# Feature columns become broadcast rows: one PE transpose each and a trip through memory, in place of eight PE products and two ACT copies

## The chip, the cores and the metric

The kernel runs on one core of one Trainium2 chip. The metric is device time in microseconds (us) of one execution; the time given for a kernel is the median of three runs. The engines go by short names: PE (TensorE, matmuls; PEld its weight loads), DVE (VectorE), ACT (ScalarE), POOL (GpSimd, here only an issuer of transfers), SP (SyncE, which issues the weight loads).

## The reference, cut to what matters

Two transformer blocks of two layers each run one after the other on x of shape [256, 1024], all in float32. The second block is conditioned: a vector `c` of 1024 numbers gives shifts, scales and gates, one number per feature.

```python
def second_block(x, c, rel_bias, w_mod, b_mod, norm_mix, norm_mlp, w_pool, pool_scale,
              w_qkv, w_o, w_up, w_down, norm_final):
    c_act = jax.nn.silu(c)
    for i in range(DEPTH):
        mod = c_act @ w_mod[i] + b_mod[i]
        sh1, sc1, g1, sh2, sc2, g2 = jnp.split(mod, 6, axis=-1)
        h = modulate(rmsnorm(x, norm_mix[i]), sh1, sc1)
        if i % N_MIXERS == 0:
            y = pool_mixer(h, w_pool[i // N_MIXERS], pool_scale[i // N_MIXERS])
        else:
            y = moba_attention(h, w_qkv[i // N_MIXERS], w_o[i // N_MIXERS], rel_bias)
        x = x + g1[:, None, :] * y
        h = modulate(rmsnorm(x, norm_mlp[i]), sh2, sc2)
        x = x + g2[:, None, :] * squared_relu_mlp(h, w_up[i], w_down[i])
    return rmsnorm(x, norm_final)
```

Five vectors of 1024 features are needed as rows, the same on all 128 partitions: `c_act` (the conditioning, multiplied with every row of `w_mod`), and the four gates (g1 and g2 of both layers; the first g1 is multiplied with the scale of the pooling mixer and called the pooling gate).

## The kernel before, in words

The stages follow one another: even mixer of the first block (0 to 176 us of the trace), MLP 0 (to 361), diff mixer (to 492), MLP 1 (to 671), pooling mixer (to 711), MLP 2 (to 890), MoBA attention (to 1026), MLP 3 (to 1205), the last norm. Nothing schedules itself: each engine has its own program, written out in order, and semaphores order the engines among each other.

Weights come as a stream of 1 MB chunks (`raw`, a ring of four, loaded by SP). ACT rounds each chunk to `whi`, DVE takes the rest `wlo`, and PE runs three float32r products for one (line 1229). In an MLP, `up(s)` makes 256 hidden features and `down(s - 2)` multiplies those of two rounds ago into four PSUM banks (4 to 7), so a round is one `up` and one `down`. ACT and DVE split the hidden features into `hh` and `hl`. Beside this, in MLP 0, 1 and 2, DVE multiplies the 16 chunks of `w_mod` (loaded by POOL into two places, `stage`, refilled when `st_done` says that a place was read) with the row of `c_act` in the tile `cb` (`mod_rows`, line 791), which gives `mod`.

In this layout a vector of 1024 features is a tile of 128 partitions by 8 columns (`cact`, `gpool`, `mod[:, 40:48]` and so on). The row form is made by two functions. `spread_col` (line 1311) is on PE: for each of the 8 columns one product of the column, repeated 128 times, with the identity, into two banks. `spread_copy` (line 523) is on ACT: two copies of 128x512 from these banks to `cb` or to `gateb` (a part of the tile `vo`). Places of the five: `cact` at the start of MLP 0, `gpool` between MLP 1 and the pooling mixer, `mod[:, 40:48]` at the start of MLP 2, `mod[:, 64:72]` at the start of the MoBA attention, `mod[:, 88:96]` at the start of MLP 3. In three MLPs PE then waits for ACT's copies (`spread_out`) ahead of `down(0)`, since the banks 6 and 7 are wanted; between MLP 1 and the pooling mixer it waits for them ahead of the transposes of `norm(5, t)`, which write banks 2 to 5.

The users of the rows are DVE's `mod_rows` (line 791) and `residual` (line 747, `work` from a bank and the gate).

Of the kernel before, what the change touches and what calls it, by code (L numbers as in the profile page):

```python
# [138 lines left out]
def build(nc, a):  # L139
# [3 lines left out]
    with ctx:  # L143
# [40 lines left out]
        hT = sb("hT", [128, 2, 30])  # L184
        gb = sb("gb", [16, 384])
        kcm = sb("kcm", [128, 30])
        cst = sb("cst", [128, 6, NT * 8])
        msq = sb("msq", [128, NT, 8])
        bank = [ctx.enter_context(nc.psum_tensor(f"bank{i}", [128, 512], fp32)) for i in range(8)]
        gdram = nc.dram_tensor("bias_rows", [16, 128 * 512], fp32, kind="Internal").ap()  # L190

        one = one_t[:, :]
        ident = con[:, C_ID:C_ID + 128]
# [57 lines left out]
        st_done = [sem(f"st_done{j}") for j in range(2)]  # L251
        col_ready, spread, spread_out = sem("col_ready"), sem("spread"), sem("spread_out")
        mod_ready = sem("mod_ready")
# [117 lines left out]
        def _(pool):  # L371
# [4 lines left out]
            for i, kv in enumerate((0, 0, 1)):  # L376
                pool.dma_start(w2[:, :, 64 * i:64 * i + 64],
                               a["cmp_w2"][kv].rearrange("(f p) n -> p f n", p=128)).then_inc(in_w2, 16)

            pool.wait_ge(e_add, 1)  # L380
            pool.wait_ge(ul_ready, ul_no(1, 0))
# [6 lines left out]
            pool.dma_start(qk[64:128, KA, :], qk[0:64, KA, :]).then_inc(ki_in, 16)  # L388
            pool.dma_start(qk[0:64, KI, :], qk[64:128, KI, :]).then_inc(ki_in, 16)

            pool.wait_ge(bias_sb, 1)
            for m in range(3):

                if m == 0:
                    pool.wait_ge(plain_used, NPLAIN)
                elif m == 1:

                    for h in range(16):
                        pool.wait_ge(used, DIFF + h)
                        pool.dma_start(bass.AP(gdram.tensor, 128 * 512 * h, [[512, 1], [512, 128], [1, 384]]),  # L400
                                       gb[h:h + 1, :].unsqueeze(1).to_broadcast([1, 128, 384])).then_inc(bias_out, 16)
                    pool.wait_ge(used, LAST_OF[3] + 1)
                else:
                    pool.wait_ge(used, LAST_OF[6] + 1)
                if m == 1:
                    pool.dma_start(fing, a["fin_g"].partition_broadcast(128)).then_inc(in_fin, 16)
                for i in range(16):
                    g = 16 * m + i
                    if g >= 2:
                        pool.wait_ge(st_done[g % 2], g // 2)  # L410
                    pool.dma_start(stage[g % 2], a["w_mod"][g]).then_inc(st_loaded[g % 2], 16)
# [3 lines left out]
            for h in range(16):  # L415
                if h >= 8:
                    pool.wait_ge(s_max["b"], h - 7)
                pool.dma_start(hank[:, h % 8, :], bass.AP(gdram.tensor, 128 * 512 * h + 127, [[511, 128], [1, T]]))\
                    .then_inc(h_in[h % 8], 16)
            pool.wait_ge(used, LAST_OF[8] + 1)  # L420
            pool.dma_start(fing, a["fin_g2"].partition_broadcast(128)).then_inc(in_fin, 16)

        @block.scalar
        def _(act):
# [43 lines left out]
            def mlp(l):  # L468
                m0 = MLPS[l]
                for t in range(NT):  # L470
# [7 lines left out]
                    nc.scalar.activation(work[:, 2 + t, :], work[:, t, :], ACT.Square).then_inc(tm_sq, 1)  # L478
                    if t == 0 and l != 1:
                        spread_copy((0, 1, 2, 4)[l], cb if l == 0 else gateb, 6)  # L480
                hi_upto(m0 + 4)
# [40 lines left out]

            def spread_copy(k, dst, b0):
                act.wait_ge(spread, k + 1)
                for j in range(2):
                    nc.scalar.activation(dst[:, 512 * j:512 * j + 512], bank[b0 + j][:, :], ACT.Copy).then_inc(spread_out, 1)

# [30 lines left out]
            for i, q in E_UNITS:  # L558
                if (i, q) in E_SWAP:
# [7 lines left out]
                    else:  # L567
                        nc.scalar.activation(qk[:, b0:b0 + 2, :], b, ACT.Copy).then_inc(e_add, 1)
                if (i, q) in E_INDEX:
                    for h in (2 * E_INDEX[i, q], 2 * E_INDEX[i, q] + 1):  # L570
                        act.wait_ge(e_is, h + 1)
                        nc.scalar.activation(rel[h], bank[3 + h % 2][:, 0:384], ACT.Relu).then_inc(e_ir, 1)
# [91 lines left out]
            for t in range(NT):  # L664
                deviation(4, (t,))
                deviation(5, (t,))
            spread_copy(1, gateb, 2)
            act.wait_ge(mod_ready, 1)
# [17 lines left out]
            for i, q in QUARTERS:  # L686
                if (i, q) in ((1, 3), (9, 3)):
                    value_copy(i // 8, 0, 2, MOBA + i, b_v)
                elif (i, q) in ((2, 0), (10, 0)):
                    value_copy(i // 8, 1, 2, MOBA + i - 1, b_v)  # L690
                    if i == 2:
                        spread_copy(3, cb, 6)
                if q == 0 and 1 <= i <= 12 and MIXER[i - 1][0] == "f":
# [20 lines left out]
        def _(dve):  # L714
# [69 lines left out]
            def mlp(l):  # L784
# [16 lines left out]
                if l == 0:  # L801
                    dve.wait_ge(spread_out, 2)
                for s in range(2, 16):
# [382 lines left out]
            mod_vectors(1)  # L1186
            dve.wait_ge(spread_out, 4)
            residual(6, halves=(0,), gate=gateb)
# [6 lines left out]
            mlp(2)  # L1195
            dve.wait_ge(spread_out, 6)
            add_and_norm(7, gateb)
# [3 lines left out]
            for i, q in QUARTERS:  # L1201
# [6 lines left out]
                lo_beside(MOBA, i, q)  # L1208
            dve.wait_ge(spread_out, 8)
            add_and_norm(8, cb)  # L1210
            lo_upto(MLP3 + 3)
            mlp(3)
            dve.wait_ge(spread_out, 10)
            dve.wait_ge(in_fin, 32)
# [6 lines left out]
        def _(pe):  # L1221
# [88 lines left out]

            def spread_col(col, b0):

                for b in range(KB):
                    ins = mm(bank[b0 + b // 4][:, 128 * (b % 4):128 * (b % 4) + 128],
                             col[:, b:b + 1].to_broadcast([128, 128]), ident, start=True, stop=True)
                ins.then_inc(spread, 1)

            def mlp(l, turns):
# [52 lines left out]
                first(0, 1)  # L1371
                if l == 0:
                    pe.wait_ge(col_ready, 2)
                    spread_col(cact, 6)
                elif l == 2:
                    pe.wait_ge(mod_ready, 2)
                    spread_col(mod[:, 40:48], 6)
                elif l == 3:
                    pe.wait_ge(mod_ready, 3)
                    spread_col(mod[:, 88:96], 6)  # L1380
                first(1, 1)
                up(2)
                if l != 1:
                    pe.wait_ge(spread_out, (2, 0, 6, 10)[l])
                down(0)
# [271 lines left out]
            for i in range(2, 14):  # L1657
                steps = even_steps(i)
                if E_CMP <= i < E_CMP + 4:
                    if i == E_CMP:  # L1660
                        pe.wait_ge(blk_ready, 1)
                        pe.wait_ge(bias_sb, 1)
                    elif i == E_CMP + 2:
# [11 lines left out]
                if i == E_CC:  # L1675
                    pe.wait_ge(in_misc, 64)
                    mm(bank[6][0:16, 0:384], relb, hot, start=True, stop=True).then_inc(bias_T, 1)
            for c in range(4):
                even_back(c, even_steps(E_OUT + c))
# [54 lines left out]
            mlp(1, False)  # L1734
            pe.wait_ge(mod_ready, 1)
            spread_col(gpool, 2)
            pe.wait_ge(spread_out, 4)
            for t in range(NT):
# [18 lines left out]
            for i, (kind, j, k) in enumerate(MIXER):  # L1757
                if i == 0:
                    both_halves(MOBA, 7)
                    pe.wait_ge(mod_ready, 3)  # L1760
                    spread_col(mod[:, 64:72], 6)
                elif kind == "v" and j == 1:
# [136 lines left out]
```

## Time and profile before

| what | value |
|---|---|
| median of 3 runs | 1220.47 us (1219.09 to 1221.52) |
| the profiled execution, its own time | 1216.48 us |
| its span, first to last instruction | 1214.6 us |
| mean granted TensorE clock | 0.985 |
| PE busy | 1136.2 us, 94% |
| DVE busy | 812.5 us, 67% |
| ACT busy | 598.5 us, 49% |

The span is the part of the execution that the trace shows; 1.9 us lie around it. All starts below are counted from the start of the span. The granted clock is a share of 2.4 GHz, of which 0.5 is 1.2 GHz. Busy shares are means over stages of different kinds: what a change is worth is read in its stage.

### The profile page before, as it was taken

The page shows a single profiled execution, that of the slowest core. Times are in us where ns is not written, and L with a number is a line of the kernel's source. Part 1 is how long each engine was busy: PE and PEld are TensorE (multiplying, and loading weights), DVE is VectorE, ACT ScalarE, POOL GpSimd, SP SyncE. Part 2 cuts the span into 40 slices and gives each one's busy share as a digit, 9 for nine tenths or more (in the row PEclk, how much of TensorE's full clock was granted, in tenths as well). Part 3 has the DMA queues.
Part 4 walks back from the last instruction along what each step waited for, and adds up shares of the span by engine and source line. Part 5 has one row for each costly group of instructions (what it writes and reads, how often), then busy time and mean ns, then how long its engine had stood idle before and what let it go on. Part 6 is the DMA issues. An engine that isn't in the chain of part 4 may idle for free.

```text
span 1214.6 us, 17892 instructions
## 1 busy us (share of the span) xinstructions
PE 1136.2 (94%) x7264; PEld 986.2 (81%) x7264; DVE 812.5 (67%) x1342; ACT 598.5 (49%) x930; POOL 53.3 (4%) x103
## 2 busy tenths in 40 slices
PE   5898999999999999999999569999999998999997
PEld 5756559999988787899998469999979886999996
DVE  5669357877776666787777659776775556655554
ACT  6345356443446575644434545344455655543442
POOL 1100000000000000000000000000010000000000
PEclk9999999999999999999999789999999999999999
DMA  8513057977758998797776038877636433654530
GB/s 306 172 71 142 36 193 292 351 272 279 298 156 136 179 142 130 289 380 284 271 285 222 21 139 328 318 269 297 247 117 212 153 140 121 213 203 174 190 122 35
DMA packets 36274, 248.57 MB, mean 205 GB/s; under 512 B 4560, under 2 KB 4704, under 8 KB 7520
## 3 DMA queue, kind: packets, MB, share of 16 engines
q1 hardware_dynamic: 26640, 189.73, 41.9%
q0 software_dynamic: 9552, 57.69, 18.3%
q8 instruction: 58, 0.95, 0.3%
q14 instruction: 24, 0.20, 0.1%
HBM read 242.55 MB, written 4.19 MB: 203 GB/s over the span
## 4 chain that ended last, share of the span: by engine, by line
PE 83%; DVE 10%; ACT 4%; issue 2%; DMA 1%; SPq 0%; DVEq 0%; ACTq 0%
PE bank L1229 71%; PE bank L1647 2%; PE bank L1411 2%; PE bank L1436 2%; DVE wlo L729 1%; PE bank L1474 1%; DVE x L749 1%; ACT vo L446 1%; DVE wlo L840 1%; DVE work L747 1%; PE bank L1307 1%; DVE ul L776 1%; PE bank L1630 1%; DMA raw<-in_stream 1%; PE bank L1711 1%
## 5 line engine op out<-in xcount | busy, mean ns | idle before, releaser
L729 DVE TENSOR_TENSOR wlo<-raw,whi 128x2048 fp32r<-128x2048 f32 (+2 forms) x143 | 324.5, 2274 | 108.2 <-ACT whi L436 108.1
L1229 PE MATMUL bank<-uh,whi 128*128 128x256 f32 x1272 | 367.4, 289 | 0.0
L1229 PE MATMUL bank<-ul,whi 128*128 128x256 f32 x1272 | 359.7, 283 | 0.0
L1229 PE MATMUL bank<-uh,wlo 128*128 128x256 f32 x1272 | 359.7, 283 | 0.0
L436 ACT ACTIVATE whi<-raw 128x2048 fp32r<-128x2048 f32 (+2 forms) x143 | 270.6, 1897 | 1.8 <-DMA raw<-in_stream 1.8
L1229 PEld LDWEIGHTS bank<-uh,whi 128*128 128x128 f32 x1272 | 243.5, 191 | 9.2 <-issue 6.7
L1229 PEld LDWEIGHTS bank<-ul,whi 128*128 128x128 f32 x1272 | 243.6, 192 | 4.0 <-issue 1.9
L1229 PEld LDWEIGHTS bank<-uh,wlo 128*128 128x128 f32 x1272 | 243.5, 191 | 0.0
L1229 PE MATMUL bank<-whi,hh 128*128 128x512 f32 x544 | 214.0, 393 | 0.0
L1229 PE MATMUL bank<-wlo,hh 128*128 128x512 f32 x544 | 212.4, 390 | 0.0
L1229 PE MATMUL bank<-whi,hl 128*128 128x512 f32 x544 | 211.8, 389 | 0.0
L494 ACT ACTIVATE hh<-work 128x512 fp32r<-128x512 f32 x56 | 35.4, 632 | 173.2 <-PE bank L1229 173.2
L1229 PEld LDWEIGHTS bank<-whi,hl 128*128 128x128 f32 x544 | 102.1, 188 | 21.8
L1229 PEld LDWEIGHTS bank<-whi,hh 128*128 128x128 f32 x544 | 102.4, 188 | 20.9 <-issue 1.6
L490 ACT ACTIVATE work<-bank 128x512 f32<-128x512 f32 x56 | 33.5, 598 | 174.1 <-PE bank L1229 174.1
L1229 PEld LDWEIGHTS bank<-wlo,hh 128*128 128x128 f32 x544 | 102.4, 188 | 18.8 <-issue 0.2
L791 DVE CUSTOM_DVE_ANT_0 qk<-qk,cb 128x1024 f32<-128x1024 f32 x96 | 113.1, 1221 | 0.0
L1229 PE MATMUL bank<-whi,uh 128*128 128x256 f32 (+2 forms) x256 | 88.4, 345 | 19.6 <-DVE ul L776 10.1
L805 DVE TENSOR_TENSOR work<-work 128x512 f32<-128x512 f32 x56 | 38.7, 691 | 74.5 <-ACT work L490 74.5
L1229 PE MATMUL bank<-wlo,uh 128*128 128x256 f32 (+2 forms) x256 | 85.1, 332 | 0.0
L1229 PE MATMUL bank<-whi,ul 128*128 128x256 f32 (+2 forms) x256 | 85.0, 332 | 0.0
L840 DVE TENSOR_TENSOR wlo<-raw,whi 128x1024 fp32r<-128x1024 f32 x56 | 67.4, 1219 | 8.5 <-ACT whi L617 8.4
(205 smaller groups left out, 1118.2 us busy)
## 6 DMA issues: line engine op xcount, KB each, us to landing
raw<-in_stream SPq DMA_DIRECT2D x176, 1024.0 KB, 4.9
qk<-in_w_mod POOLq DMA_DIRECT2D x48, 1024.0 KB, 6.0
bias_rows<-gb POOLq DMA_DIRECT2D x16, 192.0 KB, 9.1
u<-bias_rows POOLq DMA_DIRECT2D x16, 128.0 KB, 2.5
raw<-in_stream SPq DMA_DIRECT2D x2, 696.0 KB, 9.9
x<-in_x SPq DMA_DIRECT2D x2, 512.0 KB, 4.7
vo<-in_fin_g POOLq DMA_DIRECT2D x2, 512.0 KB, 6.7
out_y<-vo SPq DMA_DIRECT2D x2, 512.0 KB, 2.6
```

The costliest lines, as they stand in the source:

```text
L436: nc.scalar.activation(whi[:, c % RING, 0:w], raw[:, n % RING, 0:w], ACT.Copy).then_inc(hi_ready, 1)
L446: nc.scalar.activation(o_[:, t, 512 * h:512 * h + 512], x[:, t, 512 * h:512 * h + 512], ACT.Square, accum_out=ss[:, 2 * t + h:2 * t + h + ...
L490: nc.scalar.activation(work[:, s % 2, :], bank[s % 2][:, :], ACT.Relu).then_inc(relu_done, 1)
L494: nc.scalar.activation(hh[:, s % 2, :], work[:, s % 2, :], ACT.Square).then_inc(hh_done, 1)
L729: nc.vector.tensor_tensor(wlo[:, c % RING, 0:w], raw[:, raw_index(c) % RING, 0:w], whi[:, c % RING, 0:w].bitcast(fp32), ALU.subtract).then ...
L791: ins = nc.vector.tensor_tensor_reduce(out=stage[j][:, r, :], in0=stage[j][:, r, :], in1=cb[:, :], scale=1.0, scalar=0.0, op0=ALU.mult, op ...
L805: nc.vector.tensor_tensor(work[:, 2 + s % 2, :], work[:, s % 2, :], work[:, s % 2, :], ALU.mult)\
L840: ins = nc.vector.tensor_tensor(wlo[:, m % RING, c], raw[:, raw_index(m) % RING, c], whi[:, m % RING, c].bitcast(fp32), ALU.subtract)
L1229: ins = mm(out, st, mv, start=start and i == 0, stop=stop and i == 2, skip_group_check=True)
L1411: ins = mm(bank[3 + c][:, c0:c1], qk[rows_, qb, 128 * t:128 * t + 128], qk[rows_, kb, 0:c1 - c0], start=True, stop=True)
L1436: ins = nc.tensor.transpose(bank[5][:, 128 * k:128 * k + 128], P[:, (2 * p + c) % 4, 128 * k:128 * k + 128], ident)
L1647: ins = mm(bank[acc_of(1)[2 * t + h]][:, :], oT[c][:, k, 128 * t:128 * t + 128], w[:, k, 512 * h:512 * h + 512], start=c == 0 and k == 0, ...
```

## The change

The row form is no longer made by PE and ACT alone. PE's new `turn_columns` transposes the 128x8 tile in one product to 8 partitions by 128 (bank 6). ACT's `turned_columns` copies these 8x128 to a small tile `rowb`. POOL's `rows_to` writes them to a buffer in device memory (`feature_rows`; 8 pieces of 512 bytes), and `row_from` reads the 4 KB row back to all 128 partitions of `cb` or `gateb`. DVE waits for that read (`row_in`) instead of for ACT (`spread_out`).

The places move too: `cact` is turned in the even mixer, behind its chunk `E_QB0`, and not in MLP 0; `gpool` at the start of MLP 1, where nothing was turned before. The other three stay where they were. In MLP 1, 2 and 3 PE waits ahead of `down(0)` for ACT's small copy (`row_sb`); in MLP 0 and ahead of `norm(5, t)` it waits for nothing of this kind any more. On POOL the new transfers stand between those of `w_mod` in MLP 1 and 2 and between those of the bias rows (`hank`) in the MoBA attention.

```diff
+        rowb = sb("rowb", [8, 3, 128])
+        rdram = nc.dram_tensor("feature_rows", [5, 3, D], fp32, kind="Internal").ap()
...
+            def rows_to(k, n=1):
+
+                pool.wait_ge(row_sb, k + 1)
+                pool.dma_start(rdram[k, 0:n, :].rearrange("n (b p) -> b n p", p=128), rowb[:, 0:n, :]).then_inc(row_out[k], 16)
+
+            def row_from(k, dst, n=0):
+
+                pool.wait_ge(row_out[k], 16)
+                pool.dma_start(dst, rdram[k, n, :].partition_broadcast(128)).then_inc(row_in[k], 16)
...
+            rows_to(0)
+
+            pool.wait_ge(s_max["e"], 8)
+            row_from(0, cb[:, :])
...
+                    if m == 1 and i == 2:
+                        rows_to(1)
+                    elif m == 1 and i == 4:
+                        row_from(1, gateb)
+                    elif m == 2 and i == 2:
+                        rows_to(2)
+                    elif m == 2 and i == 4:
+
+                        pool.wait_ge(x_ready, x_no(6, 1, 1))
+                        row_from(2, gateb)
...
+                if h == 7:
+                    rows_to(3)
+                    row_from(3, cb[:, :])
...
+            rows_to(4)
+            row_from(4, gateb)
...
-                    if t == 0 and l != 1:
-                        spread_copy((0, 1, 2, 4)[l], cb if l == 0 else gateb, 6)
+                    if t == 0 and l:
+                        turned_columns((0, 1, 2, 4)[l])
...
-            def spread_copy(k, dst, b0):
-                act.wait_ge(spread, k + 1)
-                for j in range(2):
-                    nc.scalar.activation(dst[:, 512 * j:512 * j + 512], bank[b0 + j][:, :], ACT.Copy).then_inc(spread_out, 1)
+            def turned_columns(k, n=1):
+                act.wait_ge(row_ps, k + 1)
+                if k:
+                    act.wait_ge(row_out[k - 1], 16)
+                nc.scalar.activation(rowb[:, 0:n, :], bank[6][0:8, 0:128 * n].rearrange("p (n f) -> p n f", n=n), ACT.Copy)\
+                    .then_inc(row_sb, 1)
...
+                if (i, q) == (5, 0):
+                    turned_columns(0)
...
-            spread_copy(1, gateb, 2)
             act.wait_ge(mod_ready, 1)
...
-            def spread_col(col, b0):
-
-                for b in range(KB):
-                    ins = mm(bank[b0 + b // 4][:, 128 * (b % 4):128 * (b % 4) + 128],
-                             col[:, b:b + 1].to_broadcast([128, 128]), ident, start=True, stop=True)
-                ins.then_inc(spread, 1)
+            def turn_columns(*cols):
+
+                for n, col in enumerate(cols):
+                    ins = nc.tensor.transpose(bank[6][0:8, 128 * n:128 * n + 128], col, ident)
+                ins.then_inc(row_ps, 1)
...
-                if l == 0:
-                    pe.wait_ge(col_ready, 2)
-                    spread_col(cact, 6)
+                if l == 1:
+                    pe.wait_ge(mod_ready, 1)
+                    turn_columns(gpool[:, :])
                 elif l == 2:
                     pe.wait_ge(mod_ready, 2)
-                    spread_col(mod[:, 40:48], 6)
+                    turn_columns(mod[:, 40:48])
...
-                if l != 1:
-                    pe.wait_ge(spread_out, (2, 0, 6, 10)[l])
+                if l:
+                    pe.wait_ge(row_sb, (0, 2, 3, 5)[l])
...
+                elif i == E_QB0:
+                    pe.wait_ge(bias_sb, 1)
+                    pe.wait_ge(col_ready, 2)
+                    turn_columns(cact[:, :])
...
             mlp(1, False)
-            pe.wait_ge(mod_ready, 1)
-            spread_col(gpool, 2)
-            pe.wait_ge(spread_out, 4)
             for t in range(NT):
                 norm(5, t)
...
                     pe.wait_ge(mod_ready, 3)
-                    spread_col(mod[:, 64:72], 6)
+                    turn_columns(mod[:, 64:72])
```

What stands in a row at three places. First ACT's order from the end of MLP 1 into the pooling mixer, before the change: the squares of the last norm (line 446), its root (451), the two copies of the pooling gate, the scaled features (465).

```order
L446 ACTIVATE vo,ss<-x 128x512 [waits x_ready] x2
L451 ACTIVATE std<-ss,bias 128x1 [waits bias_ready,ss_ready]
L526 ACTIVATE vo<-bank 128x512 [waits spread]
L526 ACTIVATE vo<-bank 128x512
L465 ACTIVATE qk<-bank,mod,gain 128x128 [waits turned,mod_ready]
```

The same place of the changed kernel (its lines have moved down: 480 is 446, 485 is 451, 499 is 465).

```order
L480 ACTIVATE vo,ss<-x 128x512 [waits x_ready] x2
L485 ACTIVATE std<-ss,bias 128x1 [waits bias_ready,ss_ready]
L499 ACTIVATE qk<-bank,mod,gain 128x128 [waits turned,mod_ready]
L499 ACTIVATE qk<-bank,mod,gain 128x128
L499 ACTIVATE qk<-bank,mod,gain 128x128 [waits turned]
```

The two copies have gone and nothing has taken their place. Next ACT's order at the start of MLP 1 before the change: the rounding of a weight chunk (436), the first tile's relu and square (476, 478), the rounding of the fourth chunk of that MLP, and the second tile's relu.

```order
L436 ACTIVATE whi<-raw 128x2048 [waits used,loaded0]
L476 ACTIVATE work<-bank 128x512 [waits tm_ps]
L478 ACTIVATE work<-work 128x512 [waits tm_relu]
L436 ACTIVATE whi<-raw 128x2048 [waits used,loaded1]
L476 ACTIVATE work<-bank 128x512 [waits used]
```

The same place of the changed kernel (470 is 436, 510 is 476, 512 is 478):

```order
L470 ACTIVATE whi<-raw 128x2048 [waits used,loaded0]
L510 ACTIVATE work<-bank 128x512 [waits tm_ps]
L512 ACTIVATE work<-work 128x512 [waits tm_relu]
L561 ACTIVATE rowb<-bank 8x128 [waits row_out0,row_ps]
L470 ACTIVATE whi<-raw 128x2048 [waits used,loaded1]
L510 ACTIVATE work<-bank 128x512 [waits used]
```

Line 561 is new; it waits for PE's transpose, so the rounding behind it now does too. Last POOL's order in MLP 1 of the changed kernel (`qk` holds the two places of `w_mod`):

```order
L387 DMA feature_rows<-rowb 8x128 [waits row_sb]
L440 DMA qk<-in_w_mod 128x2048 [waits st_done0]
L440 DMA qk<-in_w_mod 128x2048 [waits st_done1]
L392 DMA vo<-feature_rows 128x1024 [waits row_out1]
L440 DMA qk<-in_w_mod 128x2048 [waits st_done0]
```

Before, only the loads of `w_mod` stood there; the write of the row now stands ahead of the third of the 16 loads and its read ahead of the fifth.

## Rows read from the trace of the kernel before

**Rows 1.** The page: busy time of each engine; DVE's part of the weight chunks.
```profile
PE 1136.2 (94%) x7264; PEld 986.2 (81%) x7264; DVE 812.5 (67%) x1342; ACT 598.5 (49%) x930; POOL 53.3 (4%) x103
...
L729 DVE TENSOR_TENSOR wlo<-raw,whi 128x2048 fp32r<-128x2048 f32 (+2 forms) x143 | 324.5, 2274 | 108.2 <-ACT whi L436 108.1
```

**Rows 2.** Busy time by stretch: MLP 0, MLP 1 to pooling, MoBA attention.
```profile
core 0: us, PE busy (x) PEld busy (x) DVE busy (x) ACT busy (x) POOL busy (x), PEclk, DMA share, GB/s
...
200.00:361.00 161.00, 161.00 (x1008) 145.89 (x1007) 124.63 (x139) 69.40 (x68) 7.77 (x15) 1.00 0.76 287
...
670.00:712.00 42.00, 17.74 (x98) 14.87 (x97) 31.70 (x67) 22.65 (x55) 1.05 (x2) 0.70 0.25 100
...
913.00:1027.00 114.00, 107.16 (x753) 91.26 (x754) 63.61 (x162) 65.06 (x142) 4.84 (x9) 1.00 0.45 162
```

**Rows 3.** Chain that ended last, in order of time: start us, us, what.
```profile
193.42 0.87 PE bank L1345 x8
194.29 162.36 PE bank L1229 x1020
```

**Rows 4.** Timeline of PE in MLP 0: start us, us, instructions.
```profile
185.72 1.95 PE L1314 MATMUL bank<-con,cact 128*128 128x128 f32 x16
187.42 0.36 PE L1229 MATMUL bank<-whi,uh 128*128 128x256 f32 x1
```

**Rows 5.** Timeline of PE at the start of the MoBA attention.
```profile
912.86 2.05 PE L1314 MATMUL bank<-con,mod 128*128 128x128 f32 x16 [0.65 <-DVE gain L824]
914.67 0.36 PE L1229 MATMUL bank<-uh,whi 128*128 128x256 f32 x1
```

**Rows 6.** Timeline of all engines between MLP 1 and the pooling mixer.
```profile
670.77 1.14 DVE L762 TENSOR_SCALAR vo<-x,rstd 128x256 f32<-128x256 f32 x4
671.27 1.95 PE L1314 MATMUL bank<-con,gpool 128*128 128x128 f32 x16
...
676.84 1.06 ACT L526 ACTIVATE vo<-bank 128x512 f32<-128x512 f32 x2
...
677.96 4.49 PE L1307 MATMUL bank<-con,vo 128*128 128x128 f32 x16 [4.74 <-ACT vo L526]
678.74 5.70 ACT L465 ACTIVATE qk<-bank,mod,gain 128x128 f32<-128x128 f32 x16 [0.84 <-PE bank L1307]
...
684.47 0.18 DVE L1171 COPY qk<-qk 128x8 f32<-128x8 f32 x1 [6.17 <-ACT qk L465]
```

**Rows 7.** Timeline of PE in the even mixer, around the new place of `cact`.
```profile
49.47 0.28 PE L1229 MATMUL bank<-uh,wlo 128*128 128x256 f32 x1
49.83 1.13 PE L1546 MATMUL bank<-work,con 128*128 128x512 f32 x2
```

**Rows 8.** Timeline of ACT at the start of MLP 1.
```profile
498.25 1.90 ACT L436 ACTIVATE whi<-raw 128x2048 fp32r<-128x2048 f32 x1
502.64 0.60 ACT L476 ACTIVATE work<-bank 128x512 f32<-128x512 f32 x1 [2.49 <-PE bank L1229]
```

**Rows 9.** Transfers: engine, count, KB each, median us from issue to landing.
```profile
qk<-in_w_mod POOLq DMA_DIRECT2D x48, 1024.0 KB, 6.0
bias_rows<-gb POOLq DMA_DIRECT2D x16, 192.0 KB, 9.1
...
vo<-in_fin_g POOLq DMA_DIRECT2D x2, 512.0 KB, 6.7
```

**Rows 10.** Users of `cb`: ns min/median/max, first and last start us.
```profile
L791 DVE CUSTOM_DVE_ANT_0 qk<-qk,cb x96: 1214/1220/1226, 202.9 to 885.4; 128x1024 f32<-128x1024 f32 x96
...
L747 DVE TENSOR_TENSOR work<-bank,cb x4: 683/684/692, 1012.6 to 1023.8; 128x512 f32<-128x512 f32 x4
```

**Rows 11.** Timelines of POOL (MLP 0, MLP 1) and DVE: loads of `w_mod`, their use.
```profile
215.79 0.53 POOL L411 DMA_DIRECT2D qk<-in_w_mod  x1 [7.37 <-DVE modr L791]
...
550.24 0.53 POOL L411 DMA_DIRECT2D qk<-in_w_mod  x1 [10.69 <-DVE modr L791]
...
224.29 1.22 DVE L791 CUSTOM_DVE_ANT_0 qk<-qk,cb 128x1024 f32<-128x1024 f32 x1
```

More of the change, by code:

```diff
@@ L251, in build @@
         st_done = [sem(f"st_done{j}") for j in range(2)]
-        col_ready, spread, spread_out = sem("col_ready"), sem("spread"), sem("spread_out")
+        col_ready, row_ps, row_sb = sem("col_ready"), sem("row_ps"), sem("row_sb")
+        row_out, row_in = [sem(f"row_out{k}") for k in range(5)], [sem(f"row_in{k}") for k in range(5)]
         mod_ready = sem("mod_ready")
@@ L691, in _ @@
                     if i == 2:
-                        spread_copy(3, cb, 6)
+                        turned_columns(3)
                 if q == 0 and 1 <= i <= 12 and MIXER[i - 1][0] == "f":
@@ L801, in mlp @@
                 if l == 0:
-                    dve.wait_ge(spread_out, 2)
+                    dve.wait_ge(row_in[0], 16)
                 for s in range(2, 16):
@@ L1186, in _ @@
             mod_vectors(1)
-            dve.wait_ge(spread_out, 4)
+            dve.wait_ge(row_in[1], 16)
             residual(6, halves=(0,), gate=gateb)
@@ L1195, in _ @@
             mlp(2)
-            dve.wait_ge(spread_out, 6)
+            dve.wait_ge(row_in[2], 16)
             add_and_norm(7, gateb)
@@ L1208, in _ @@
                 lo_beside(MOBA, i, q)
-            dve.wait_ge(spread_out, 8)
+            dve.wait_ge(row_in[3], 16)
             add_and_norm(8, cb)
@@ L1212, in _ @@
             mlp(3)
-            dve.wait_ge(spread_out, 10)
+            dve.wait_ge(row_in[4], 16)
             dve.wait_ge(in_fin, 32)
@@ L1371, in mlp @@
                 first(0, 1)
-                if l == 0:
-                    pe.wait_ge(col_ready, 2)
-                    spread_col(cact, 6)
+                if l == 1:
+                    pe.wait_ge(mod_ready, 1)
+                    turn_columns(gpool[:, :])
                 elif l == 2:
                     pe.wait_ge(mod_ready, 2)
-                    spread_col(mod[:, 40:48], 6)
+                    turn_columns(mod[:, 40:48])
                 elif l == 3:
                     pe.wait_ge(mod_ready, 3)
-                    spread_col(mod[:, 88:96], 6)
+                    turn_columns(mod[:, 88:96])
                 first(1, 1)
                 up(2)
-                if l != 1:
-                    pe.wait_ge(spread_out, (2, 0, 6, 10)[l])
+                if l:
+                    pe.wait_ge(row_sb, (0, 2, 3, 5)[l])
                 down(0)
@@ L1661, in _ @@
                         pe.wait_ge(blk_ready, 1)
-                        pe.wait_ge(bias_sb, 1)
+                        pe.wait_ge(row_sb, 1)
                     elif i == E_CMP + 2:
```

## The prediction

> **What bounds the kernel now.** I read the busy times of the page first, then the chain that ended last, then the time by stretch, then the timelines around the five places. PE is busy for 1136 us of a span of 1214.6 us [rows 1]. In the MLPs it is the only thing that counts: MLP 0 shows 161.00 us of PE in a stretch of 161.00, and the chain runs for 162.36 us through PE's products alone (the other three MLPs read alike) [rows 2, 3]. In such a stretch every tenth of a microsecond that PE is spared comes off the end, as long as ACT, DVE and the weights keep ahead. The MoBA attention is nearly so: PE works for 107.16 of 114 us [rows 2]. Between MLP 1 and the pooling mixer it is the other way round: PE has 17.74 us of work in 42, and DVE and ACT hand the chain to each other [rows 2]; there a PE product is free and an ACT copy on the way is not.
>
> **The products removed, MLP 0, 2 and 3.** One column set as before is 16 matmul records (eight products of two passes each) and keeps PE from 185.72 to 187.42, so 1.70 us, in the middle of gapless work [rows 4]; the places in MLP 2 and 3 show the same distance. One transpose takes its place. The kernel has eight fp32 transposes with 128 moving columns in a row at 0.87 us, so 0.11 us each [rows 3]. MLP 0 loses its products altogether: 1.70 us. MLP 2 and 3 save 1.70 - 0.11 = 1.59 us each. Bounds for a transpose: 0.11 us from that row above; from below nothing; and from the slowest row, 16 transposes in 4.49 us at half clock, 0.28 us [rows 6]. I take 0.11, since these two places stand in a warm stream like that of row 193.42.
>
> The Trainium skill ("TensorE: Matmul & The Clock Gate", Part 4: PE-mode transpose) puts a transpose at about 275 ns in one kernel's context; the row of this kernel has less than half of that per transpose, and the measurement decides. By the page's figure each of the five would cost 0.17 us more and the sum would shrink by about 0.6 us.
>
> **MoBA attention.** Here PE starts its products at 912.86, released by DVE's last gain, and its next matmul at 914.67: 1.81 us [rows 5]. The wait for the gain stays. The transpose pays the start behind idle time, which I put at 0.25 us (near the 0.28 above); saved 1.56 us. ACT's two copies behind it, 1.06 us for a pair elsewhere [rows 6], also shrink to one of 8x128, but PE does not wait for them here.
>
> **Between MLP 1 and pooling.** This is the one place where ACT's copies are on the path. The first tile's scaled rows are there at 670.77 + 1.14 = 671.91, yet PE turns them only at 677.96, because it waits for the copies, which ACT can start only at 676.84, behind its squares and roots. ACT's scaled features begin at 678.74 and DVE, idle for 6.17 us, goes on when they end [rows 6]. Without the copies PE turns the first tile around 672, and ACT begins the 16 features where it began the copies, at 676.84: 678.74 - 676.84 = 1.90 us earlier. The second tile's transposes then must keep up with ACT (5.70 us for 16, so 0.36 us each, against 0.28 us on PE); they can cost a little, so I take 1.8 us, with 1.06 (the copies alone) and 1.90 as bounds. PE's idle time from 673.2 to 678 moves and does not grow, so I put no price on the clock, whose mean in this stretch is 0.70 anyway [rows 2].
>
> **What is added.** In MLP 1 PE has one transpose more in a full stretch: 0.11 us, 0.2 us with its switch, and I take 0.2. In the even mixer the new transpose stands ahead of a group of matmuls after which PE waits for DVE anyway: the last begins at 49.47, these follow each other at 0.12 us, and the next product begins at 49.83, so 0.24 us are waiting [rows 7]. It costs 0; without this cover 0.2.
>
> ACT's new wait in MLP 1 has the rounding of the fourth chunk behind it. PE's transpose comes one product of 24 matmuls (2.9 us at 0.12) ahead of the one that releases ACT at 502.64, so near 499.8; with the small copy the rounding starts at about 500.2 instead of 498.25 and ends at 502.1. ACT sat idle for 2.49 us until 502.64 [rows 8], so the wait uses up most of that idle time and nothing more. DVE's part of the chunk, 2.27 us [rows 1], is then done at 504.4, and `down(0)` wants it only after 48 matmuls and eight transposes more, 502.6 + 5.8 + 0.9 = 509.3. In MLP 2 and 3 that wait exists today and becomes shorter.
>
> The transfers: five writes of 4 KB and five reads of 512 KB. A write to memory from this queue takes 9.1 us (192 KB), a 512 KB read of one row to 128 partitions 6.7 us [rows 9]; 15.8 us for a round trip, 0 from below. The first row is made near 49 us and wanted at 202.9; the tightest is the fourth, made at 913 and wanted at 1012.6, some 99 us later [rows 5, 10]. So DVE's new waits cost nothing. For the bandwidth, a 512 KB read more against 1 MB for each weight chunk, at a DMA share of 0.76 in an MLP [rows 2], is less than half a chunk, once per MLP.
>
> The Trainium skill ("DMA: Bandwidth & Descriptors", Anatomy of one DMA) says that most of a fixed 2 us is the receipt of the write, longest where memory is the target. By its fit a round trip would be some 5 us, an estimate; the rows of this kernel are longer, and by either the sum is the same.
>
> **Sum.** 1.70 + 1.59 + 1.59 + 1.56 + 1.8 - 0.2 = 8.04 us. The profiled execution took 1216.48 us and so should become 1208.4; the median of the runs is 4.0 us above it, and I take the saving from there: 1220.47 - 8.0 = 1212.5 us. With the bounds together the saving is between 6.5 us (0.28 for every transpose, 1.06 in the pooling place, the covers gone) and 8.4 us, and the median itself moves by 1 us or so: 1211 to 1215 for this case alone. About 0.2%, 2.4 us, is what a measurement of this kernel can tell from no change.
>
> **Rivals.**
>
> Half of it is absorbed. The savings in the MoBA attention and the pooling place do not arrive, since DVE's own work follows there: DVE is busy for 63.61 of 114 us and ACT for 65.06, and PE already idles for 6.8 us there [rows 2]. For it: PE waits there for DVE's gain, which does not move. Against: after that wait the chain goes on through PE. Saving 8.0 - 1.56 - 1.8 = 4.7, time 1215.8 us.
>
> The freed time fills with waits. If ACT, DVE or the weights are right behind PE in the MLPs, only the pooling place pays: 1.8 us, 1218.7 us, the same within the measurement. For it: DVE has 124.63 of 161 us and the DMA share is 0.76. Against: PE shows no gap at all there [rows 2], while a supplier at its limit would show some.
>
> Slower: POOL's queue holds up `w_mod`. In MLP 1 and 2 the 512 KB read stands ahead of the fifth load. That load is issued at 215.79 and used at 224.29 in MLP 0, 8.5 us against 6.0 to landing, so 2.5 us to spare [rows 9, 11]. If the read's 6.7 us came wholly ahead of it, DVE would be 4.2 us late. PE needs DVE's hidden features of a round only one round later or more, and a round is 10.69 + 0.53 = 11.2 us [rows 11]; so this hurts only from a read of 13.7 us on. At four times its row, 26.8 us, PE would stand for 26.8 - 2.5 - 11.2 = 13.1 us twice: 1220.47 - 8.0 + 26.2 = 1238.7 us. For it: the loads of one queue follow each other and MLP 1 is loaded at 0.76. Against: the same form of read lands in 6.7 us today.
>
> **How the numbers follow.** The forecast holds 0.80, half absorbed 0.09, filled with waits 0.06, the blocked queue 0.05. Predicted is the forecast's 1212.5. The range takes in the half-absorbed case above, and below the largest saving with the scatter of two medians: 1209.5 to 1216.5. Faster by over 0.2% are the first two, 0.89; within 0.2% the third, 0.06; slower 0.05.
>
> **What would show it.** In the changed profile the line of the column products should have five records in place of 80; the next matmul should follow within 0.3 us in MLP 2 and 3. The stretch from the end of MLP 1 to the first matmul of MLP 2 should be 1.8 us shorter, ACT's scaled features following its root at once. DVE should show no wait for a row's transfer, and the loads of `w_mod` should still land in about 6 us. I would be wrong if PE shows gaps in an MLP where there were none, if the MoBA stretch from the gain to the last norm is not shorter, or if ACT in MLP 1 starts its second relu later than PE's product ends.

## The result and the profile after

The changed kernel took 1208.68 us (1206.65 to 1210.93, four executions) against 1220.05 us for the kernel before beside it: a ratio of 0.9908, interval 0.989 to 0.9926. It is faster, as forecast, but by 11.4 us in place of 8.0, and 1208.68 lies 0.8 us below the range. The two profiled executions differ by less: 1216.48 and 1208.93 us, 7.55 us. The other 3.8 us lie between a profiled execution and its median: 1220.05 is 3.57 us above the one, 1208.68 is 0.25 us below the other.

First the page of the changed kernel: busy time of each engine, and the group of products with `cb` with its idle time.

```profile
PE 1131.3 (94%) x7189; PEld 982.0 (81%) x7189; DVE 812.3 (67%) x1342; ACT 594.5 (49%) x925; POOL 58.6 (5%) x113
...
L828 DVE CUSTOM_DVE_ANT_0 qk<-qk,cb 128x1024 f32<-128x1024 f32 x96 | 113.1, 1220 | 0.3 <-DMA qk<-in_w_mod 0.3
```

PE has 75 records fewer than in [rows 1], ACT five, and DVE waits 0.3 us for `w_mod` and never for a row; PE waits nowhere for ACT's small copy. Next PE's timeline at three places: the former place of the products in MLP 0, the place in MLP 2, the place in the MoBA attention.

```profile
185.64 0.28 PE L1266 MATMUL bank<-wlo,uh 128*128 128x256 f32 x1
185.76 0.28 PE L1266 MATMUL bank<-whi,ul 128*128 128x256 f32 x1
185.88 0.28 PE L1266 MATMUL bank<-whi,uh 128*128 128x256 f32 x1
...
719.82 0.28 PE L1266 MATMUL bank<-whi,ul 128*128 128x256 f32 x1
719.94 0.27 PE L1351 MATMUL bank<-con,mod 128*8 128x128 f32 x1
719.96 0.36 PE L1266 MATMUL bank<-whi,uh 128*128 128x256 f32 x1
720.16 0.28 PE L1266 MATMUL bank<-wlo,uh 128*128 128x256 f32 x1
...
907.79 0.39 PE L1266 MATMUL bank<-whi,ul 128*128 128x512 f32 x1
908.83 0.27 PE L1351 MATMUL bank<-con,mod 128*8 128x128 f32 x1 [0.65 <-DVE gain L861]
908.86 0.36 PE L1266 MATMUL bank<-uh,whi 128*128 128x256 f32 x1
```

The record of a transpose lasts 0.27 us, but what counts is the distance of the starts: it starts 0.12 us behind the product ahead of it, the next product follows after 0.02 us, and the one behind that after 0.20 in place of 0.12. So the stream loses 0.10 to 0.11 us (720.16 - 719.82 = 0.34 for what takes 0.24 without a transpose). In the MoBA attention PE still waits 0.65 us for the same gain as in [rows 5], and its next product comes 0.03 us behind the transpose, in place of 1.81 us.

All engines between MLP 1 and the pooling mixer, the answer to [rows 6]:

```profile
669.62 1.14 DVE L799 TENSOR_SCALAR vo<-x,rstd 128x256 f32<-128x256 f32 x4
...
670.12 1.13 PE L1344 MATMUL bank<-con,vo 128*128 128x128 f32 x8
...
675.49 0.29 ACT L485 ACTIVATE std<-ss,bias 128x1 f32<-128x1 f32 x1
675.69 5.68 ACT L499 ACTIVATE qk<-bank,mod,gain 128x128 f32<-128x128 f32 x16
...
676.62 2.76 PE L1344 MATMUL bank<-con,vo 128*128 128x128 f32 x8 [5.37 <-DVE vo L799]
...
681.40 0.17 DVE L1208 COPY qk<-qk 128x8 f32<-128x8 f32 x1 [4.25 <-ACT qk L499]
```

The first tile is turned as soon as DVE has scaled it, long before ACT wants it, ACT's features follow its last root at once, and DVE idles for 4.25 us where it idled for 6.17.

ACT's timeline at the start of MLP 1, as [rows 8]:

```profile
498.62 0.27 ACT L561 ACTIVATE rowb<-bank 8x128 f32<-8x128 f32 x1 [1.52 <-PE bank L1351]
498.79 1.90 ACT L470 ACTIVATE whi<-raw 128x2048 fp32r<-128x2048 f32 x1
501.49 0.60 ACT L510 ACTIVATE work<-bank 128x512 f32<-128x512 f32 x1 [0.80 <-PE bank L1266]
```

The transfers, as [rows 9]:

```profile
qk<-in_w_mod POOLq DMA_DIRECT2D x48, 1024.0 KB, 6.0
...
vo<-feature_rows POOLq DMA_DIRECT2D x3, 512.0 KB, 9.3
...
cb<-feature_rows POOLq DMA_DIRECT2D x2, 512.0 KB, 5.9
...
feature_rows<-rowb POOLq DMA_DIRECT2D x5, 4.0 KB, 4.4
```

ACT's new wait has eaten into its idle time (0.80 us are left of 2.49), and the second relu still starts when PE's product ends. The loads of `w_mod` land in 6.0 us as before.

### The profile page after: what moved, and what is told of

The parts are those of the page before. It is cut to its first block, busy times and chain, and to the rows that moved or that the text cites. A ratio compares the mean times of both kernels' runs of the same rounds, so it can differ in the third digit from the quotient of the medians.

```text
span 1207.1 us, 17753 instructions
## 1 busy us (share of the span) xinstructions
PE 1131.3 (94%) x7189; PEld 982.0 (81%) x7189; DVE 812.3 (67%) x1342; ACT 594.5 (49%) x925; POOL 58.6 (5%) x113
## 4 chain that ended last, share of the span: by engine, by line
PE 83%; DVE 10%; ACT 4%; issue 2%; DMA 1%; SPq 0%; DVEq 0%; ACTq 0%
PE bank L1266 72%; PE bank L1683 2%; PE bank L1447 2%; PE bank L1472 1%; DVE wlo L766 1%; PE bank L1510 1%; DVE x L786 1%; ACT vo L480 1%; DVE wlo L877 1%; DVE work L784 1%; PE bank L1344 1%; DVE ul L813 1%; PE bank L1666 1%; DMA raw<-in_stream 1%; PE bank L1751 1%
## 5 line engine op out<-in xcount | busy, mean ns | idle before, releaser
L1266 PEld LDWEIGHTS bank<-whi,uh 128*128 128x128 f32 x256 | 52.3, 204 | 26.2 <-issue 16.5
```

The source lines that it names most:

```text
L1266: ins = mm(out, st, mv, start=start and i == 0, stop=stop and i == 2, skip_group_check=True)
```

## The experiments

The kernels are the changed one with a tuple that names the rows that go through memory (0 the conditioning, 1 the pooling gate, 2 to 4 the gates of MLP 2, MoBA, MLP 3); the others are made as before, with products and copies, at the old places. Where no tuple is named, all five go through memory.

```diff
+VIA = (0, 1, 2, 3, 4)
...
-                    turn_columns(mod[:, 40:48])
+                    turn_columns(mod[:, 40:48]) if 2 in VIA else spread_col(mod[:, 40:48], 6)
```

Medians of one kernel differ by more than some of these effects. So each profiled execution was also cut into stages: from the start of ACT's first square of one norm to that of the next (line 446 before, 480 after; the changed kernel's MLP 0 is 352.67 - 167.85 = 184.82 us, before 353.93 - 167.33 = 186.60). The table gives each stage less that of before; "pooling" is from the end of MLP 1 to the end of the pooling mixer. A star marks a stage whose length PE's clock changes: the trace shows other products at half clock (granted 0.50) there than before's, whose own even mixer holds one such stretch of 3.4 us. A stretch at half clock behind which PE waits for DVE anyway, as at the start of MLP 3 in the changed kernel, costs nothing and has no star. MLP 2 has a stretch at half clock near its start in every profile; where the same stretch lies 0.2 us earlier or later the stage moves too (-1.55 to -1.77 without a star), and this has no star.

| run | even mixer | MLP 0 | diff mixer | MLP 1 | pooling | MLP 2 | MoBA | MLP 3 |
|---|---|---|---|---|---|---|---|---|
| before, us | 162.92 | 186.60 | 129.59 | 182.48 | 36.98 | 188.26 | 122.89 | 188.04 |
| changed | +0.56* | -1.79 | 0.00 | +0.11 | -1.92 | -0.95* | -1.78 | -1.67 |
| e1 none | +3.12* | -0.02 | +0.08 | -0.02 | +0.01 | -0.01 | 0.00 | +0.01 |
| e2 pool | -1.63* | -0.01 | +1.56* | +0.08 | -1.92 | +0.76* | +0.62* | +0.01 |
| e3 all but pool | +2.33* | -1.78 | +1.62* | -0.01 | 0.00 | -1.55 | -0.98* | -0.16* |
| e4 gates 2 to 4 | +0.03 | -0.02 | +0.02 | -0.02 | 0.00 | -1.63 | -0.99* | -0.17* |
| e5 all | -1.78* | -1.79 | +0.01 | +0.11 | -1.91 | -0.93* | -1.77 | -1.68 |
| e6 one turn | +0.18* | -1.80 | +0.01 | +0.11 | -1.92 | -1.02* | -2.50 | -1.77 |
| e7 products kept | -0.09* | -0.02 | +1.44* | +0.12 | -1.93 | +0.82* | -1.79 | +1.58* |
| e8 reads x4 | +2.10* | -1.79 | +0.03 | +0.69 | -1.92 | -0.78* | -0.97* | -0.16* |
| e9 conditioning | +2.28* | -1.78 | +1.61* | 0.00 | +0.02 | +0.09 | 0.00 | +0.01 |
| e10 pool products | -0.18* | -1.80 | +1.52* | +0.10 | -1.93 | -1.76 | -0.99* | -0.19* |
| e11 pool copies | +0.19* | -1.77 | +1.55* | +0.09 | -0.93 | -0.72* | -1.77 | -1.67 |
| e12 all | +0.13* | -1.79 | +1.61* | +0.11 | -1.91 | -1.77 | -1.00* | -0.19* |

**One part at a time.** e1 has `VIA = ()`, e2 `(1,)`, e3 `(0, 2, 3, 4)`, e4 `(2, 3, 4)`, e9 `(0,)`. Theory A says that each place saves its own stage difference, B that more was freed than those stages show.

> The kernel before, instruction for instruction, timed against itself, to see how far executions of one kernel lie apart and in which stage. Theory A (the savings add up stage by stage to 8.7 us, and the rest of the 11.4 us by the medians is where a single execution happens to lie): ratio 1.000, and where this profile is longer than the 1214.6 us span of the first one, the difference lies in a stretch that the change does not touch (even mixer, or the clock after the pooling mixer). Theory B (the change saves some 3 us more that the first profile of before happened not to show, in the pooling place): ratio 1.000 as well, but this profile, if its own time is near 1220, shows the stretch from the end of MLP 1 to the first matmul of MLP 2 about 3 us longer than the 42.5 us of the first profile.

> Only the pooling gate goes through memory; the other four rows as before. Theory A: 1.9 us less from ACT's two copies, 0.1 more in MLP 1, so 1.8 us faster, ratio 0.9985. Theory B: about 4.5 us faster, ratio 0.996.

> The change with the pooling gate alone put back to column products and ACT copies. Theory A: 1.77 (conditioning) + 1.68 + 1.77 + 1.68 (three gates) = 6.9 us faster than before, ratio 0.9943. Theory B: the same 6.9 us, and so 4.5 us slower than the full change, not 1.8.

> Only the three gates made from mod (MLP 2, MoBA attention, MLP 3) go through memory. Theory A: 1.68 + 1.77 + 1.68 = 5.1 us faster, ratio 0.9958. A rival C (the weights and ACT stand right behind PE there): under 2 us. Theory B says 5.1 us too.

> Only the conditioning goes through memory; the other four rows are made as before. A: MLP 0 is 1.8 us shorter, and the transpose and the small copy in the even mixer stand under waits and cost nothing, so 1.8 us in all, a ratio of 0.9985; the even mixer without a spell at half clock takes the 161.1 us that it takes in the changed kernel. B (something in the even mixer is paid): the even mixer is longer by 0.2 to 0.5 us at the same clock, and the ratio nearer to 0.999.

Measured, as ratios to before with their intervals: e1 1.0001 (0.999 to 1.0012), e2 0.9986 (0.9975 to 0.9997), e3 0.9951 (0.9935 to 0.9966), e4 0.9965 (0.9951 to 0.9979), e9 0.998 (0.997 to 0.9989). A's figure lies in every interval; B's 0.996 for e2 doesn't. B's other figure, e3 4.5 us above the full change, the medians do not exclude (3.2 to 6.0 us above the three medians of the full change). The stages do: at pooling e3 is 1.9 us longer, in MLP 1 it is 0.1 us shorter, and else the two differ by PE's clock alone. In the stages without a star each place gives what it gives in the full change and leaves the others alone: -1.9 at pooling in e2, -1.78 in MLP 0 in e3 and e9. The even mixer of e5, with the transpose and with no half-clock stretch, takes 161.1 us, that of e2, without the transpose and also without a stretch, 161.3: the new place costs nothing that shows. This covers an edit of the even mixer that the diff ahead leaves out: at its product `E_CMP` PE now waits for `row_sb`, ACT's small copy, and before for `bias_sb`.

**The whole change again**, twice, on two other chips.

> The changed kernel once more, with more executions. A (the stages add up): the stages of the two profiled executions give back 1.8 us in MLP 0, 1.9 between MLP 1 and pooling, 1.7 in MLP 2, 1.8 in MoBA and 1.7 in MLP 3, less 0.1 in MLP 1, so 8.7 us: a ratio of 0.9929 against the kernel before, and the 11.4 us of the first medians were the scatter of four executions. B (the parts help each other, the whole pays more than its stages): the ratio stays at 0.991 or below, a saving of 11 us.

> The changed kernel a third time, for the size of the saving. A (8.7 us in the stages, the rest of the first medians is which stretches fell to half clock): a ratio near 0.993, and a profiled execution whose stages without such a stretch repeat 1.8, 1.9, 1.7, 1.8 and 1.7 us. B (some 10 to 11 us in every execution): a ratio of 0.991 or below.

e5: 1210.87 against 1219.82 us, ratio 0.9915 (0.9895 to 0.9934). e12: 1211.53 against 1220.32 us, 0.9919 (0.9905 to 0.9932). Both pairs of medians are 8.8 to 9.0 us apart, a quotient of 0.9927 and 0.9928, which is A's figure. The ratios stand nearer to B's 0.991, but their intervals hold A's 0.9929 too, so the times do not decide; the unstarred stages of the changed kernel, e5 and e12 agree to 0.02 us. What a star is, show windows at the same two places of the program (columns as [rows 2]), first of e5:

```profile
412.00:418.00 6.00, 5.83 (x44) 5.35 (x45) 4.17 (x8) 3.27 (x5) 0.00 (x0) 1.00 0.94 104
1020.00:1026.00 6.00, 6.00 (x53) 5.98 (x52) 4.55 (x9) 5.25 (x10) 0.00 (x0) 1.00 0.01 3
```

and then of e12, where the start of each stage lies some 2 us later:

```profile
414.00:420.00 6.00, 6.00 (x34) 5.52 (x34) 3.19 (x7) 2.24 (x3) 0.00 (x0) 0.72 0.91 94
1022.00:1028.00 6.00, 5.83 (x36) 5.64 (x37) 4.23 (x13) 4.92 (x10) 0.00 (x0) 0.72 0.00 0
```

One program, and in the second place 53 matmuls in six microseconds at a granted clock of 1.00 and 36 at 0.72, a mean of the two levels 1.2 and 2.4 GHz. PE's timeline of e12 at the first place: after a wait of 2.87 us for DVE its products begin 0.12 us apart and go on 0.21 us apart.

```profile
413.88 1.12 PE L1800 MATMUL bank<-work,con 128*128 128x512 f32 x2 [2.87 <-DVE bank L974]
...
415.19 0.28 PE L1302 MATMUL bank<-uh,whi 128*128 128x256 f32 x1
415.32 0.37 PE L1302 MATMUL bank<-ul,whi 128*128 128x256 f32 x1
...
415.70 0.41 PE L1302 MATMUL bank<-uh,whi 128*128 128x256 f32 x1
415.91 0.41 PE L1302 MATMUL bank<-ul,whi 128*128 128x256 f32 x1
```

e5 has the same wait of 2.87 us there, and its products stay 0.12 us apart.

```profile
412.17 1.13 PE L1800 MATMUL bank<-work,con 128*128 128x512 f32 x2 [2.87 <-DVE bank L974]
```

Against the same stage without it, one such stretch costs 1.6 to 2.3 us in the even mixer (4 to 5 where two or three fall into it, as in e1, e3, e8 and e9), 1.4 to 1.6 in the diff mixer, 0.7 to 1.0 in MLP 2 and 0.6 to 0.8 in the MoBA attention; the two at the start of MLP 3 cost 1.5.

**The products put back, unread.**

```diff
+                if l == 0:
+                    unread(cact)
...
+                    unread(mod[:, 40:48])
...
+                    unread(mod[:, 88:96])
```

> The changed kernel, but PE still makes the eight products of a column in MLP 0, 2 and 3; nobody reads or waits for them. A (PE's time is what was saved there): each of the three stages is 1.70 us longer than in the changed kernel, 5.1 us together, a ratio to before of 0.997. C (what was saved is the wait for ACT's two copies): the three stages and the time stay as in the changed kernel, 0.993.

MLP 0 is 1.77 us longer than in the changed kernel (-0.02 against -1.79), MLP 2 also (+0.82 against -0.95, both with the star), MLP 3 3.25, of which 1.5 is the star. The time is 1217.98 us, 0.9984 (0.9972 to 0.9997). By the stages A is right and C falls: what is paid in an MLP is PE's time. The ratio that A named, 0.997, lies just outside the interval, and the star in MLP 3 goes that way. PE's timeline of e7 in MLP 0 shows where 1.77 comes from:

```profile
185.41 0.28 PE L1302 MATMUL bank<-whi,ul 128*128 128x256 f32 x1
185.53 1.95 PE L1394 MATMUL bank<-con,cact 128*128 128x128 f32 x16
187.23 0.36 PE L1302 MATMUL bank<-whi,uh 128*128 128x256 f32 x1
187.44 0.28 PE L1302 MATMUL bank<-wlo,uh 128*128 128x256 f32 x1
```

1.70 us from the products to the next matmul, as [rows 4], and 0.21 from that one to its successor, where 0.12 is usual: the return to the stream costs 0.08 to 0.09 more.

**What the pooling place pays.** e10 puts the eight products back there, unread; e11 ACT's two copies, out of banks that are ready and into an idle place, with PE waiting for neither. Each ran once and is read by its stages alone.

```diff
+            for b in range(KB):
+                mm(bank[2 + b // 4][:, 128 * (b % 4):128 * (b % 4) + 128],
+                   gpool[:, b:b + 1].to_broadcast([128, 128]), ident, start=True, stop=True)
             for t in range(NT):
                 norm(5, t)
```

```diff
+            for j in range(2):
+                nc.scalar.activation(work[:, 2 + j, :], bank[6 + j][:, :], ACT.Copy)
             act.wait_ge(mod_ready, 1)
```

> The changed kernel, with the eight products of the pooling gate made by PE between MLP 1 and pooling as before, but read and waited for by nobody. A (ACT's copies are what was paid there): the stretch from the squares behind MLP 1 to the squares behind the pooling mixer stays at 28.5 us. P (PE's products and the wait for them are what was paid): it is 1.7 to 1.9 us longer.

> The changed kernel, with ACT's two copies of 128x512 between MLP 1 and pooling put back, out of banks that are ready anyway, read by nobody and without PE waiting for them. A: the stretch is longer by the copies alone, 1.06 us, and the other 0.85 us of the 1.9 was PE's transposes behind ACT. W (ACT's time is all of it): longer by 1.9 us. P (PE): no longer than 28.5 us.

e10 leaves the stretch as short as in the changed kernel (-1.93), e11 makes it 0.99 us longer: A holds in both, P and W fall. The timeline of e11, PE's turning of the first tile, ACT's last root, copies and features:

```profile
671.21 1.13 PE L1380 MATMUL bank<-con,vo 128*128 128x128 f32 x8
...
676.58 0.29 ACT L501 ACTIVATE std<-ss,bias 128x1 f32<-128x1 f32 x1
676.78 1.06 ACT L731 ACTIVATE work<-bank 128x512 f32<-128x512 f32 x2
677.74 5.70 ACT L515 ACTIVATE qk<-bank,mod,gain 128x128 f32<-128x128 f32 x16
```

The features start behind the copies at once, since PE turned the tile before. So about half of the 1.9 us was ACT's two copies and half PE's turning behind them, for which ACT then waited 0.84 us [rows 6]. No run made this second half by itself: it is the remainder, and it agrees with that row.

**The slower rival's condition.** The row is read four times in MLP 1 and MLP 2, each read issued when the last has landed, ahead of the fifth load of `w_mod`.

```diff
-                pool.dma_start(dst, rdram[k, n, :].partition_broadcast(128)).then_inc(row_in[k], 16)
+                for j in range(4 if k in (1, 2) else 1):
+                    if j:
+                        pool.wait_ge(row_in[k], 16 * j)
+                    pool.dma_start(dst, rdram[k, n, :].partition_broadcast(128)).then_inc(row_in[k], 16)
```

> The changed kernel with the read of the row in MLP 1 and in MLP 2 made four times, one after the other has landed, ahead of the fifth load of w_mod. This makes the condition of the slower rival. With the 9.3 us of a read as the changed kernel's trace has it, the fifth load starts 37 us later. R (the rival's arithmetic, PE stands for what exceeds 2.5 us and one round of 11.2 us): 23 us twice, 46 us slower than the changed kernel. D (two rounds are covered, and DVE catches up afterwards): 12 us twice, 24 us slower. A (all of it is covered): no change.

POOL's timeline of e8 in MLP 1, the four reads and the loads behind them:

```profile
521.27 0.53 POOL L409 DMA_DIRECT2D vo<-feature_rows  x1 [0.24 <-issue]
530.97 0.53 POOL L409 DMA_DIRECT2D vo<-feature_rows  x1 [9.17 <-DMA vo<-feature_rows]
535.87 0.53 POOL L409 DMA_DIRECT2D vo<-feature_rows  x1 [4.38 <-DMA vo<-feature_rows]
541.27 0.53 POOL L409 DMA_DIRECT2D vo<-feature_rows  x1 [4.88 <-DMA vo<-feature_rows]
541.79 1.04 POOL L459 DMA_DIRECT2D qk<-in_w_mod  x2
```

DVE's timeline of e8, the product that waits for the load:

```profile
549.70 1.23 DVE L867 CUSTOM_DVE_ANT_0 qk<-qk,cb 128x1024 f32<-128x1024 f32 x1 [12.72 <-DMA qk<-in_w_mod]
```

DVE stood for 12.72 us, and MLP 1 became 0.69 - 0.11 = 0.58 us longer, MLP 2 0.15 to 0.17. None of the three expectations fits. R and D had the delay wrong: POOL waited 9.17 us for the first read but only 4.38 and 4.88 for the next two, and with MLP 1 starting 1.7 us later than in the changed kernel the fifth load (541.79 against 526.70) was 13.4 us late, not 37. A is nearly right: for the delay that came about, the rival's rule (what exceeds a round of 11.2 us) gives 12.7 - 11.2 = 1.5 us, and less was paid. The cover that the prediction named is real. What PE then waited for, 0.29 us in MLP 1 and 0.24 in MLP 2, was not the hidden features but `wlo`, DVE's part of a weight chunk.

The median, 1216.37 us (0.9971, 0.9953 to 0.999), is 5.5 us above e5's on the same chip, of which the stages explain 0.75. The profiled execution has 3.9 us more than e5's in the starred even mixer and 2.3 in the starred MoBA and MLP 3. The ten executions lie between 1210.7 and 1221.98 us, wider than any other kernel here; whether some of them paid more for the reads isn't shown.

**A further step.** Turning both late gates together, behind the third chunk of the MoBA attention:

```diff
-                    pe.wait_ge(mod_ready, 3)
-                    turn_columns(mod[:, 64:72])
...
+                    if i == 2:
+                        pe.wait_ge(mod_ready, 3)
+                        turn_columns(mod[:, 64:72], mod[:, 88:96])
```

> The gates of MoBA and MLP 3 are turned together, behind the third chunk of MoBA, and MLP 3 turns nothing. A: PE no longer stands for DVE's last gain (0.65 us) nor does the transpose in MoBA's start, and one transpose less in MLP 3 saves 0.15: the MoBA stage is 0.6 us shorter, MLP 3 0.15, in all 0.7 to 0.8 us below the changed kernel, too little for the medians and to be read from the stages. Rival (the wait only moves on): ACT's small copy, now behind a copy of features, or the read of the row comes late, and the MoBA stage is no shorter or longer.

MoBA is 0.72 us shorter than in the changed kernel, MLP 3 0.10. PE's timeline there has no wait left between the two kinds of product:

```profile
907.21 0.39 PE L1266 MATMUL bank<-whi,ul 128*128 128x512 f32 x1
907.43 0.28 PE L1266 MATMUL bank<-uh,whi 128*128 128x256 f32 x1
```

The median, 1209.7 against e5's 1210.87, goes the same way and cannot resolve it (0.9913, 0.9896 to 0.993). By the stages it is the shortest version.

## Why the prediction was right in kind and short in size

**The mechanism.** All six terms stand in the stages, in the order of the sum, measured for forecast: 1.78 for 1.70 (MLP 0), 1.68 for 1.59 (MLP 2, from 14.16 to 12.48 us between the start of the first 48 products behind the norm and that of the long run, below; the table's stage also holds a star), 1.68 for 1.59 (MLP 3), 1.78 for 1.56 (MoBA), 1.92 for 1.8 (pooling), -0.11 for -0.2 (MLP 1). Together 8.7 us for 8.0. The MLP terms were short by the 0.08 us that the matmul after the products loses; the term for MoBA by the "start behind idle time, which I put at 0.25 us", which is 0.03; the pooling term by a caution that wasn't needed, since the second tile's transposes, 2.76 us for eight, kept up with ACT. The largest saving was added up too low as well: with nothing for a transpose and 1.90 at pooling, the bounds that the prediction names, it is 3 x 1.70 + 1.81 + 1.90 = 8.8 us and not 8.4, and the 8.7 lie inside it. That the other edits cost nothing (even mixer, ACT's wait in MLP 1, the transfers, DVE's waits) is what the stages, the idle times and e8 show. The chains of before and of the changed kernel in MLP 2 (columns as [rows 3]):

```profile
716.72 5.74 PE bank L1229 x48
...
730.88 154.21 PE bank L1229 x984
```

```profile
714.35 5.74 PE bank L1266 x48
...
726.83 154.22 PE bank L1266 x984
```

**The step that failed** is the last one, from the profiled execution to the median: "the median of the runs is 4.0 us above it, and I take the saving from there", with "the median itself moves by 1 us or so". The changed kernel's first median lies 0.25 us below its profiled execution and not 4.0 above. Its three medians are 1208.68, 1210.87 and 1211.53 us, 2.9 apart, from four to six executions each that lie between 1206.64 and 1212.55. From the median that the prediction starts from, 8.7 us give 1211.8, which is in the range; the two repeats fell 0.9 and 0.3 us below that, the first median 3.1 us. All 15 executions of the changed kernel together have a median of 1210.60 us, in the range, and 78 of before's program one of 1219.86. So of the 3.8 us between 1212.5 and 1208.68 the terms of the sum account for 0.7, the median of before, which was taken too high, for 0.6, and the four executions that lay below their kind for 1.9, by chance as far as the runs show; 0.6 us is left over. One cause of such differences is shown: the half-clock stretches, each worth 0.6 to 2.3 us, which come and go between executions of the same program. Of the 4.0 us between before's profiled execution and its median, e1 shows the kind: the same program, 3.2 us longer, 3.12 of them in a starred even mixer. Against before's profiled execution, the stars of the changed kernel's took back 0.56 + 0.73 us, which is why those two differ by 7.5 and not by 8.7.

**What stays open** is how often such stretches come in either kernel and what they cost. The three ratios of the full change (0.9908, 0.9915, 0.9919) lie below the 0.9929 of its stages, as if it lost less to them. The clock does not say so: its granted mean is 0.980 over the 15 executions of the changed kernel and 0.981 over 73 of before. The medians of three other runs point the other way: e3, e4 and e7 save 5.1, 3.9 and 1.8 us, where the stages without stars give 6.9, 5.1 and 3.4. Their profiles all hold the star at MLP 3, and so does e12's, but not the changed kernel's and e5's, which are the same program as e12. The star is in none of the four kernels that only make products there (before, e1, e2, e9) and in six of the ten that transpose (e3, e4, e7, e8, e10, e12); one of these, e7, makes the products as well. One profile of each kernel settles no frequency, so what lies between the stages' 8.7 us and the whole executions, 0.6 us by the medians and 1 to 2.5 us by the ratios, is not explained.

**The rivals.** Half absorbed falls (pooling and MoBA arrived in full), so does filled with waits (PE has no new gap in an MLP). The blocked queue falls already in the changed kernel: its fifth load in MLP 1 (526.70) waited for DVE's use of the place, not for the read, and DVE waits 0.3 us for `w_mod` in all. e8 shows that a load 13.4 us late costs 0.6 us. (The share of 0.76 that the prediction gives MLP 1 is that of MLP 0 [rows 2]; MLP 1 shows 0.77 from 530 to 650 us.)

The Trainium skill ("TensorE: Matmul & The Clock Gate", Part 4: PE-mode transpose) gives about 275 ns for a transpose in one kernel's context: that is the length of the record here, 270 ns. In a stream of matmuls the place that it takes is 0.11 us, and at the end of a wait 0.03.

## What to carry to other kernels

Price an instruction in a full stream by the distance of the starts around it, two instructions on: the record's length and the first distance both mislead. Where ACT sits on a chain between two engines, a copy costs its own time and also what it holds up on the engine that feeds ACT next; here that doubled it. Last, compare stages of profiles before medians when the effect is below one per cent: stages without a change of clock repeated within 0.1 us here (MLP 2, which starts at half clock, within 0.22), while single executions lie up to 4.2 us from their median, e8's up to 5.7.

## What the hardware showed beyond that

After issuing a 512 KB read of one row to 128 partitions, POOL waited 8.2 and 9.2 us for it where it followed two 1 MB loads on its queue (e8, MLP 2 and MLP 1), and 4.4 to 5.5 us where it was issued alone behind another such read. A write of 4 KB, in eight pieces, took 4.4 us to land (median of five in the changed kernel, 1.5 to 4.9), about as long as such a read alone. And after the same wait of 2.87 us PE went on at full clock in one execution (e5) and fell to half clock in another (e12).
